# Prompt attention in a hybrid decoder step: score passes over stacked high and low halves

### Which function is being tuned?

```python
s_c = einsum('bqgrd,bngd->bqgrn', qi, kc) * scale         # 32 compressed keys
p_c = masked_softmax(s_c, m_c);  o_c = einsum(p_c, vc)
imp = sum over r of p_c, pairs of compressed keys added    # importance of 16 blocks
_, idx = lax.top_k(imp + forced_or_invalid, 8)             # 8 blocks of 64 keys
s_s = einsum('bqgrd,bqgksd->bqgrks', qi, k_sel) * scale    # causal mask
o_s = einsum(masked_softmax(s_s), v_sel)
s_w = einsum('bqgrd,bkgd->bqgrk', qi, k_w) * scale         # last 512 keys
o_w = einsum(masked_softmax(s_w), v_w)
return gt[..., 0:1] * o_c + gt[..., 1:2] * o_s + gt[..., 2:3] * o_w
```

### What was edited?

The high halves of the queries are stored twice, on both halves of the partitions (`QQ[g]`), and a new tile `KK[b][g]` has the high keys on group g's 64 partitions and the low keys on the other 64. One pass `KK` x `QQ` over 128 rows gives high x high and low x high. The second pass, `KE` x `QLM`, now contracts over all 128 rows for both groups, for which the unused rows of `QLM0` are zeroed. The compressed keys are stacked in the same way (`KCC[g]`; two passes a head instead of three, the second still over 64 rows), and the units of the maxima multiply `QQ` with `KK` over 128 rows. GpSimd makes the doubles: two copies of 64 x 4096 for the queries, four of 64 x 1024 for the keys, and the zeroing. TensorE waits for these before its first unit. `QQ[0]`, `QQ[1]` lie in the first halves of `XH` and `XL`, `KK` in the second half of `XH`, where `QH` was.

```diff
-    QH = place("QH", [P, R, TP], F32R, r_xh)
+    QQ = [XH, XL]
+    KK = [[place(f"KK{b}{g}", [P, NP_TOK], F32R, r_xh + (2 * b + g) * size(NP_TOK)) for g in range(G)] for b in range(2)]
...
-    KL = [place("KL0", ...), place("KL1", ...)]
-    KCH = place("KCH", ...)
-    KCL = place("KCL", ...)
+    KCC = [place(f"KCC{g}", [P, NB], F32R, r_xl + 4 * size(NP_TOK) + g * size(NB)) for g in range(G)]
...
-        STACK = [slice(0, HD + MR), slice(0, P)]
-        HIGHS = [(QT[:, r, 0:NP_TOK], QH[:, r, 0:NP_TOK]) for r in range(R)] + \
+        HIGHS = [(QT[HALF[g], :, 0:NP_TOK], QQ[g][HALF[g], 0:R, 0:NP_TOK]) for g in range(G)] + \
             [(kv(name)[HALF[g], 0:NP_TOK], KE[b][g][HALF[g], :]) for b, name in enumerate(("ks", "kw")) for g in range(G)] + \
...
+        TWICE = [(QQ[g][HALF[g], 0:R, 0:NP_TOK], QQ[g][HALF[1 - g], 0:R, 0:NP_TOK], g + 1) for g in range(G)] + \
+            [(KE[b][g][HALF[g], :], KK[b][g][HALF[g], :], G + 2 * b + g + 1) for b in range(2) for g in range(G)]
+        LOWS = [(QT[HALF[g], :, 0:NP_TOK], QQ[g][HALF[g], 0:R, 0:NP_TOK], QLM[g][HALF[g], :, 0:NP_TOK], G) for g in (1, 0)] + \
+            [(kv(name)[HALF[g], 0:NP_TOK], KE[b][g][HALF[g], :], KK[b][g][HALF[1 - g], :], G + 2 * b + g + 1)
              for b, name in enumerate(("ks", "kw")) for g in range(G)] + \
...
             pool.memset(QLM[1][HALF[0], :, :].bitcast(F32), 0.0).then_inc(q_zero, 1)
+            for src, dst, ready in TWICE:
+                pool.wait_ge(q_hi, ready)
+                pool.tensor_copy(dst, src.bitcast(F32)).then_inc(q_twice, 1)
+            pool.wait_ge(q_lo, 2 * G + 1)
+            pool.memset(QLM[0][HALF[1], :, :].bitcast(F32), 0.0).then_inc(q_twice, 1)
...
-                        pe.matmul(out, qh, KCH[HALF[g], :], start=True, stop=False)
-                        pe.matmul(out, ql, KCH[HALF[g], :], start=False, stop=False)
-                        mm = pe.matmul(out, qh, KCL[HALF[g], :], start=False, stop=True)
+                        pe.matmul(out, QQ[g][:, r, tile_q], KCC[g][:, :], start=True, stop=False)
+                        mm = pe.matmul(out, QLM[g][HALF[g], r, tile_q], KCC[g][HALF[g], :], start=False, stop=True)
...
-                        mm = pe.matmul(PS[:, b + h, 0:w], QH[HALF[g], item[2], tile_q], KE[kind][g][HALF[g], at:at + w],
+                        mm = pe.matmul(PS[:, b + h, 0:w], QQ[g][:, item[2], tile_q], KK[kind][g][:, at:at + w],
...
-                pe.matmul(out, KL[kind][HALF[g], keys], qh, start=True, stop=False)
-                pe.matmul(out, KE[kind][g][HALF[g], keys], qh, start=False, stop=False)
+                pe.matmul(out, KK[kind][g][:, keys], QQ[g][:, 0:R, tile_q], start=True, stop=False)
...
-                pe.matmul(out, KE[kind][g][STACK[g], keys], QLM[g][STACK[g], :, tile_q], start=False, stop=True).then_inc(p_b, 1)
+                pe.matmul(out, KE[kind][g][:, keys], QLM[g][:, 0:R, tile_q], start=False, stop=True).then_inc(p_b, 1)
...
-            pe.wait_ge(q_zero, 1)
+            pe.wait_ge(q_twice, len(TWICE) + 1)
```

More of the change, by code:

```diff
@@ L181, in build @@
     r_xh, r_xl = r_x + size(4, TP), r_x + size(KT, TP) + size(4, TP)
-    QH = place("QH", [P, R, TP], F32R, r_xh)
+    QQ = [XH, XL]
+    KK = [[place(f"KK{b}{g}", [P, NP_TOK], F32R, r_xh + (2 * b + g) * size(NP_TOK)) for g in range(G)] for b in range(2)]
     QLM = [place("QLM0", [P, R, TP], F32R, r_y), place("QLM1", [P, R, NP_TOK], F32R, r_w)]
     KE = [[place(f"KE{b}{g}", [P, NP_TOK], F32R, r_xl + (2 * b + g) * size(NP_TOK)) for g in range(G)] for b in range(2)]
-    KL = [place("KL0", [P, TP], F32R, r_y + size(R, TP) + size(2, TP)), place("KL1", [P, TP], F32R, r_f)]
-    KCH = place("KCH", [P, NB], F32R, r_xl + 4 * size(NP_TOK))
-    KCL = place("KCL", [P, NB], F32R, r_xl + 4 * size(NP_TOK) + size(NB))
+    KCC = [place(f"KCC{g}", [P, NB], F32R, r_xl + 4 * size(NP_TOK) + g * size(NB)) for g in range(G)]
     assert 4 * size(NP_TOK) + 2 * size(NB) <= size(4, TP) and size(R, NP_TOK) <= size(RING + 1, 1024)
@@ L310, in build @@
         p_cin, p_cexp, p_cpc = sem("p_cin"), sem("p_cexp"), sem("p_cpc")
-        q_hi, q_lo, q_zero, v_ones = sem("q_hi"), sem("q_lo"), sem("q_zero"), sem("v_ones")
+        q_hi, q_lo, q_zero, q_twice, v_ones = sem("q_hi"), sem("q_lo"), sem("q_zero"), sem("q_twice"), sem("v_ones")
         cv_hi, cv_lo = sem("cv_hi"), sem("cv_lo")
@@ L379, in build @@
         AT_ROWS = [HD, 0]
-        STACK = [slice(0, HD + MR), slice(0, P)]
-        HIGHS = [(QT[:, r, 0:NP_TOK], QH[:, r, 0:NP_TOK]) for r in range(R)] + \
+        HIGHS = [(QT[HALF[g], :, 0:NP_TOK], QQ[g][HALF[g], 0:R, 0:NP_TOK]) for g in range(G)] + \
             [(kv(name)[HALF[g], 0:NP_TOK], KE[b][g][HALF[g], :]) for b, name in enumerate(("ks", "kw")) for g in range(G)] + \
[L384 to L388, removed]
+            [(KCT[HALF[g], 0:NB], KCC[g][HALF[g], :]) for g in range(G)] + \
+            [(ATC[:, AC_CAUS:AC_CAUS + P], CAUSR[:, :]), (ATC[:, AC_WM:AC_WM + P], FARR[:, :]), (ident, IDR[:, :])]
+        TWICE = [(QQ[g][HALF[g], 0:R, 0:NP_TOK], QQ[g][HALF[1 - g], 0:R, 0:NP_TOK], g + 1) for g in range(G)] + \
+            [(KE[b][g][HALF[g], :], KK[b][g][HALF[g], :], G + 2 * b + g + 1) for b in range(2) for g in range(G)]
+        LOWS = [(QT[HALF[g], :, 0:NP_TOK], QQ[g][HALF[g], 0:R, 0:NP_TOK], QLM[g][HALF[g], :, 0:NP_TOK], G) for g in (1, 0)] + \
+            [(kv(name)[HALF[g], 0:NP_TOK], KE[b][g][HALF[g], :], KK[b][g][HALF[1 - g], :], G + 2 * b + g + 1)
              for b, name in enumerate(("ks", "kw")) for g in range(G)] + \
-            [(KCT[:, 0:NB], KCH[:, :], KCL[:, :], R + 5)]
+            [(KCT[HALF[g], 0:NB], KCC[g][HALF[g], :], KCC[g][HALF[1 - g], :], 3 * G + g + 1) for g in range(G)]
         N_STORES = []
@@ L789, in unit @@
                     for r in range(R):
-                        qh, ql = QH[HALF[g], r, tile_q], QLM[g][HALF[g], r, tile_q]
                         out = PS[:, b, r * NB:(r + 1) * NB]
-                        pe.matmul(out, qh, KCH[HALF[g], :], start=True, stop=False)
-                        pe.matmul(out, ql, KCH[HALF[g], :], start=False, stop=False)
-                        mm = pe.matmul(out, qh, KCL[HALF[g], :], start=False, stop=True)
+                        pe.matmul(out, QQ[g][:, r, tile_q], KCC[g][:, :], start=True, stop=False)
+                        mm = pe.matmul(out, QLM[g][HALF[g], r, tile_q], KCC[g][HALF[g], :], start=False, stop=True)
                 elif kind == "turn":
@@ L831, in scores @@
                 keys, tile_q = slice(kb * P, (kb + 1) * P), slice(i * P, (i + 1) * P)
-                qh = QH[HALF[g], :, tile_q]
-                pe.matmul(out, KL[kind][HALF[g], keys], qh, start=True, stop=False)
-                pe.matmul(out, KE[kind][g][HALF[g], keys], qh, start=False, stop=False)
+                pe.matmul(out, KK[kind][g][:, keys], QQ[g][:, 0:R, tile_q], start=True, stop=False)
                 edge = CAUSR if kb == i else FARR if kind == WINDOW and kb == i - 4 else None
@@ L1075, in conv_norm @@
                 act.wait_ge(s_outT, 4)
-                for n in range(R + 2 * G):
+                for n in range(4 * G):
                     split_high(n)
@@ L1082, in conv_norm @@
                     act.activation(SQC[:, :, :], CA[:, :, c * CH:(c + 1) * CH], ACT.Square).then_inc(ln_sq, 1)
-                for n in range(R + 2 * G, len(HIGHS)):
+                for n in range(4 * G, len(HIGHS)):
                     split_high(n)
```

### What does the profiler show before the change?

One profiled execution on the slowest core, in us unless ns is written; L12 is line 12 of the kernel. 1 busy time (PEld: TensorE's weight loads), 2 busy tenths in 40 slices (PEclk: granted clock), 3 DMA queues, 4 the chain that ended last, 5 costly groups with the idle time before them and its releaser, 6 DMA issues.

```text
span 3210.2 us, 39027 instructions
## 1 busy us (share of the span) xinstructions
PE 2968.7 (92%) x15709; PEld 2594.9 (81%) x15709; DVE 1227.7 (38%) x2069; ACT 486.8 (15%) x724; POOL 667.3 (21%) x359
## 2 busy tenths in 40 slices
PE   8978786899999889999999999888999999999996
PEld 8978644444444779999999998788889999999994
DVE  4997125435443133222222223772252222222224
ACT  3011112112222122000000000421040000000002
POOL 3431000000000212223333232132222322332320
PEclk9987876558988999999999999998999999999998
DMA  4104540000000201111111110110101111111101
GB/s 152 53 26 139 139 143 1 0 1 1 1 1 0 109 27 36 44 39 39 52 46 39 46 46 33 25 56 27 40 27 46 46 39 39 41 51 46 43 16 56
DMA packets 82854, 145.02 MB, mean 45 GB/s; under 512 B 26382, under 2 KB 54286, under 8 KB 82446
## 3 DMA queue, kind: packets, MB, share of 16 engines
q1 hardware_dynamic: 60126, 129.68, 12.4%
q10 hardware_dynamic: 22640, 14.16, 1.5%
HBM read 134.88 MB, written 13.07 MB: 46 GB/s over the span
## 4 chain that ended last, share of the span: by engine, by line
PE 83%; DVE 11%; ACT 2%; issue 2%; DMA 1%; SPq 1%; DVEq 0%; ACTq 0%
PE PS L565 45%; PE PS L546 6%; PE PS L551 5%; PE PS L550 5%; PE PS L848 5%; DVE CA L1323 2%; PE PS L833 2%; PE PS L656 2%; PE PS L838 2%; PE PS L818 2%; PE PS L616 1%; DVE Y L1493 1%; PE PS L834 1%; DVE HT L1667 1%; PE PS L625 1%
## 5 line engine op out<-in xcount | busy, mean ns | idle before, releaser
L565 PE MATMUL PS<-XH,WH 128*128 128x364 f32 x3048 | 682.1, 332 | 61.6 <-ACTq L1000 16.3
L525 POOL CAST WH<-RAW 128x1024 fp32r<-128x1024 f32 x177 | 200.3, 1132 | 2419.1 <-PE PS L565 1365.2
L565 PE MATMUL PS<-XL,WH 128*128 128x364 f32 x3048 | 677.4, 331 | 0.0
L565 PE MATMUL PS<-XH,WL 128*128 128x364 f32 x3048 | 676.7, 330 | 0.0
L565 PEld LDWEIGHTS PS<-XH,WH 128*128 128x128 f32 x3048 | 535.2, 190 | 65.1 <-issue 40.3
L565 PEld LDWEIGHTS PS<-XL,WH 128*128 128x128 f32 x3048 | 535.2, 190 | 0.0
L565 PEld LDWEIGHTS PS<-XH,WL 128*128 128x128 f32 x3048 | 533.8, 189 | 0.0
L527 POOL TENSOR_TENSOR WL<-RAW,WH 128x1024 fp32r<-128x1024 f32 x177 | 464.6, 2625 | 14.2
L1667 DVE TENSOR_TENSOR HT<-SL,PS 128x1092 f32<-128x1092 f32 x44 | 56.9, 1292 | 868.1 <-PE PS L565 851.2
L546 PE MATMUL PS<-HH,WH 128*128 128x364 f32 x1056 | 351.9, 333 | 15.2 <-DVE HL L1673 8.1
L551 PE MATMUL PS<-HL,WH 128*128 128x364 f32 x1056 | 348.9, 330 | 0.0
(11 more groups left out here) (247 smaller groups left out, 2515.2 us busy)
## 6 DMA issues: line engine op xcount, KB each, us to landing
RAW<-wst SPq DMA_DIRECT2D x174, 512.0 KB, 3.4
KVP<-cache SPq DMA_DIRECT2D x64, 128.0 KB, 2.2
XRAW<-xT SPq DMA_DIRECT2D x8, 546.0 KB, 10.1
Y<-xT SPq DMA_DIRECT2D x8, 546.0 KB, 7.4
yT<-Y ACTq DMA_DIRECT2D x3, 1456.0 KB, 9.7
PG<-cache SPq DMA_DIRECT2D x64, 64.0 KB, 2.3
PG<-cache ACTq DMA_DIRECT2D x64, 64.0 KB, 2.2
win_old<-win_past SPq DMA_DIRECT2D x1, 4032.0 KB, 15.9
```

Of the source, the lines that this page charges most:

```text
L525: pool.tensor_copy(WH[:, s, :], RAW[:, s, :]).then_inc(hi_done, 1)
L565: mm = pe.matmul(PS[:, 3 * bank_set + c, 0:CH], w, x[:, k, c * CH:(c + 1) * CH], start=(q == 0 and w is hi and x is XH), stop=(q == len(ks ...
```

### How fast was the old version?

| | us |
|---|---|
| median of 3 runs | 3233.34 |
| lowest and highest | 3194.07, 3235.97 |
| the profiled execution | 3212.16 |
| its span in the trace | 3210.2 |
| prompt attention in it, 528.0 to 1053.6 | 525.6 |
| mean granted TensorE clock over the span | 0.925 |
| TensorE busy over the span | 2968.7 |
| VectorE, ACT, GpSimd busy | 1227.7, 486.8, 667.3 |

### What was predicted before the run?

TensorE's instruction order bounds prompt attention, half of it paid at half clock. Before phase 0 -3, phases 0 to 7 -77, phases 8 to 15 -78, preparation +5: -153 us from 3212.16 gives 3059, 8 in 10 between 3005 and 3125.

### Did it help?

The kernel now needs 4.5% less time.

| | us |
|---|---|
| median of 4 runs after | 3074.34 |
| lowest and highest | 3072.34, 3077.17 |
| before, beside it (median of 4) | 3234.65 |
| ratio | 0.9545, 95% interval 0.9458 to 0.9632 |
| the profiled execution | 3072.34 |

The kernel became 160 us faster in the medians. Forecast were 3059 us and 3005 to 3125. The two profiled executions differ by 139.8 us, and of these 137.6 lie ahead of the end of prompt attention, which is now at 916.0 instead of 1053.6. The score lines are now 834 (the first pass), 837 (edge) and 838 (the second), the maxima 820, the compressed scores 795 and 796, the doubles 535 and the zeroing 537.

What follows compares the result with a forecast made beforehand.

Steps and rivals of the forecast that it cites:

- The step: Prompt attention's 132 steps: removing one pass and both row changes takes a step from 1.95 to 1.35 us at full clock.
- The rival by which the bare loads stay: Score steps: each pass still pays 0.12 us whatever its rows, giving 3127 us; chance 10%.
- The visits: Maxima visits in prompt attention: two row changes fewer save 0.38 us each at full clock, six visits a late phase.
- The compressed scores: Compressed scores of each phase: 12 short passes in 1.44 us become 8 at the same 0.11, minus 0.56 us.
- Phases 8 to 15: Late prompt attention, 272.8 us: steps, visits, compressed scores and clock save 95 us, new waits cost 17; net 78 less.
- The wait: Third selected unit, phases 8 to 15: TensorE waits for VectorE's bank, 2.4 us on average, 17 us over seven phases.
- Phases 0 to 7: Early prompt attention, 225.4 us: 56 us from shorter work plus 31 from clock, minus 10 of waits; net 77 less.
- the clock term: Phases 0 to 7: half of the 124 us left at 1.2 GHz goes to 2.4 GHz, 31 us less.
- The rival that the clock doesn't follow: Prompt attention: low-clock stretches stay low, so the 31 us and some 15 of the 19.6 don't come; 3105 us; 8%.
- Ahead of phase 0 and the preparation: The 27.4 us before phase 0 lose 3; GpSimd's copies beside VectorE's tight list add 5 us to the start.
- VectorE as the bound: Rival: VectorE's chain of maxima, selection and norm sets each phase, adding 3 us to 15 phases; 3104 us; 8%.
- The slower rival: Prompt attention: TensorE, waiting for VectorE each phase, is held at 1.2 GHz throughout; stage 599 us, kernel 3285; chance 3%.

Runs made afterwards that it cites:

- Experiment 1: Kernel after the change, with the first score pass issued twice, so three passes a step, all over 128 rows; 3109.92 us, ratio 0.9604.
- experiment 2: Kernel after the change, with the first score pass over group g's 64 rows only, leaving out low keys x high queries; 3131.29 us, ratio 0.967.
- Experiment 5: Kernel after the change, with the norm's pieces moved from after the fourth window maximum to after the fourth selected one; 3053.39 us, ratio 0.946.
- experiment 3: Kernel after the change, with an extra 8-column pass over 64 rows before each step and the first score pass issued twice; 3141.31 us, ratio 0.9701.
- experiments 1 to 5 and 8: Against the kernel after, 4 reorders every second head's compressed passes, 3073.74 us; 8 adds the late norm to that, 3052.26 us; the others have their own lines.

### Why was the prediction right, and where it was off?

**The step.** Forecast 1.35 us, measured 1.31. Experiment 1 prices the pass at 0.25 us, experiment 2 the two changes of rows at 0.40; together 0.65, where the step became shorter by 0.64. The rival by which the bare loads stay is refuted: it had a steady step of 1.62.

The Trainium skill, TensorE: Matmul & The Clock Gate (Part 3, The mechanism), says that weight loads overlap passes in flight only when the row group differs, and, a few lines above, that a load into the background weight buffer is pulled ahead too. The trace contradicts the first sentence as it stands: 128-row passes follow each other in 0.22 to 0.24 us with 0.213 us of columns, and the load of line 838 begins 0.24 us ahead of its pass. Whether the buffer does this, no run here shows. TensorEngine Tiling (Array Packing) in the Trainium skill (Key Properties) says that a change of tiling mode drains the engine, without a price. The trace has a price for the change of height, 0.2 us each in a steady step and 0.1 between short passes. It doesn't tell a drain from the load of 0.18 to 0.19 us that lies bare at the change.

**The visits.** Forecast a gain of 0.38 us each, measured 0.32 (0.67 less 0.35).

**The compressed scores.** This term failed: "8 at the same 0.11". The short passes before all had 64 rows; the new ones alternate, and pay 0.21 us. The unit takes 1.6 to 1.7 us at full clock where 0.88 was forecast, so it gained nothing, and the miss is 0.8 us a phase, 5 to 6 us in each group of phases. I had priced the change of rows for the step and forgotten it in the next paragraph.

**Phases 8 to 15.** Forecast 78 us less, measured 64. The wait was named in its place and hardly mis-sized: line 820 waits for the third selected unit's bank once in each of the seven phases, 1.4 to 2.9 us and 2.0 in the mean (2.4 forecast), and TensorE rests 16 us more, forecast 17. What wasn't foreseen is that falls of the clock stay: three of 3.4 us in this stretch, at 711, 752 and 834 us, two of them behind such waits. Experiment 5, without the longer waits, has none and 5.9 us less busy time. With the compressed scores that is 11 of the 14 us; the visits lack another 2.5 and the steps give 3.7 more than forecast, so 4 to 5 us are not assigned.

**Phases 0 to 7.** Forecast 77 us less, measured 71. The clock went further than assumed: at 0.91, 18% of 154.4 us or 28 us stand at 1.2 GHz, where I left 62. By the forecast's own terms, in which time that turns is halved, that alone would give 17 us more (96 of 124 us turned instead of 62), and yet the gain is 6 us less. The compressed scores explain 6 to 7 of these 23. One error of the clock term can be seen: it halved all of the 124 us, though TensorE rests for part of them (26.1 us before and 36.2 after in this stretch), and a wait for another engine isn't halved with TensorE's clock. The size of this wasn't measured, and the remainder stays open; the 6 us are two misses that mostly cancelled, which is luck. Rest rose by 10 us, as forecast. That full rows and closed gaps would lift the clock came true, and experiment 3 shows that closing the gaps was not needed for it. Why the half-height passes go with a low clock stays open. The rival that the clock doesn't follow is refuted.

**Ahead of phase 0 and the preparation.** 27.4 us became 24.5, forecast 3 less. The preparation was priced at +5; the path from the centring on became 3.4 us longer (31.5 against 28.2), by the collision with the patterns, and 2.1 longer in experiments 1 to 5 and 8. The patterns and the first subtraction lost 3.4 and 0.7 us, close to the 4 us that the prediction worked out for the overlap with VectorE's tight list. The start moved by only 0.4 us, because the centring in this execution began 3 us earlier; that was luck.

**VectorE as the bound** was half right: not the bound of each phase, but its norm piece set where TensorE waited.

**The median.** The forecast took 3059 us for the median as well as for the profiled execution, though the profiled execution before lay 21 us under its median, and gave less spread as the reason. That came true: the four runs after lie within 5 us, with the median 2 us above the profiled one, where those before lie 63.5 us apart.

The sum: 13.9 and 6.0 us too much credited in the phases, 4.6 too much charged at the start, and 2.0 us gained behind the stage give the 13 us between 3059 and 3072.34. The slower rival needed TensorE at 1.2 GHz in the late phases; their clock was 0.98.

### What carries over to other kernels?

A pass over half the rows costs more than its share: beside idle rows it pays at each change of height, and here the one long fall of the clock in the dense phases came with such passes. Stack two short contractions where they share the moving operand, and keep what stays half-height in one run. Then look at once for the engine that was just fast enough before; moving one operation of it by a few places was worth some 20 us more.

### What did the runs show of the hardware that was not expected?

- A pass of 8 columns over 64 rows ahead of full passes lengthens a step by 0.39 us (1.56 in experiment 1, 1.95 in experiment 3), nearly as much as the 512-column half pass of experiment 2. The changes of height cost, far more than the columns.
- At an equal step of 1.95 us the granted clock was 0.59 in phase 13 of the kernel before and 1.00 in phases 8 to 15 of experiment 3; yet phase 12 of the kernel before, with half-height passes in every step too, stood at 1.00.
- The clock can be low with TensorE busy throughout: 0.50 from 943.2 to 984.2 us in the kernel before, with 41.00 of 41.00 us busy.
- After waits of 2.23, 2.88 and 3.39 us inside an otherwise dense stage the clock fell for some 3.4 us; after others of 2.02 and 2.69 it did not. In experiment 5, with at most 0.94 us of wait, phases 8 to 15 had no fall.
- At a change of height the weight load (0.19 us) starts with its own pass, between passes of one height 0.24 us ahead of it.
